# Moving a convolution behind a chain of triangular inverses in a two-block kernel

### What does this kernel compute?

```python
def second_block(x, mem, ...):
    h = rms_norm_2(x, norm_mix_g[l])
    p = h @ w_in[l]
    q, pc, pr = jnp.split(p, [ATT_WIDTH, ATT_WIDTH + 2 * CONV_WIDTH], axis=-1)
    mem_n = rms_norm_2(mem, norm_mem_g[l])
    o_att = memory_cross_attention(q, mem_n, w_mk[l], w_mv[l])
    o_conv = conformer_conv(pc, conv_w[l], ...)      # 31 taps, LayerNorm over 384 channels, silu
    o_rwkv = rwkv7_bidirectional(pr, ...)            # two scans over 256 tokens, 6 heads of 64, GroupNorm, gate
    x = x + jnp.concatenate([o_att, o_conv, o_rwkv], axis=-1) @ w_out[l]
    x = x + expert_choice_ffn(rms_norm_2(x, norm_ffn_g[l]), w_router[l], w_e_gate[l], w_e_up[l], w_e_down[l])
    return rms_norm_2(x, final_norm_g)
```

### What was edited?

The taps of the convolution are spread anew: rounds 0 to 16 do one each (round 0 two), rounds 17 to 21 the last 13. Its mean, variance and normalisation move from rounds 17 to 22 to rounds 21 to 23, behind the scans' outputs. `out_first` runs as one block in round 23: four PSUM banks of two column blocks, first the two attention terms of all, then the three convolution terms; its additions on VectorE come after the GroupNorm (round 28). GpSimd does its part of the GroupNorm ahead of the convolution's mix and into a tile of its own (`VW`). In the attention units the splitting of a gate slab (`cut`) is put directly behind the even units' exponentials (ScalarE) and score work (VectorE). The small second-block weights (`pack2`) are asked for by ScalarE in the MLP, and the copies that free their place wait for the attention's end only. At eight places products whose result nobody reads are added or resized (`warm`, `filling`).

```diff
@@ tensor @@
+                if s == 0:
+                    warm("warm_mg", 2)
...
-            warm("warm1", 7)
+            warm("warm1", 10)
...
+            warm("warm_mem", 5)
             two(mem_weigh, 2)
...
-            def out_first(c):
+            def out_first():
+
                 pe.wait_ge(*emptied("mem_mix"))
-                pe.wait_ge(*at("cv_pool", "mix"))
-                b = take(("xa", c))
-                dot(b[:, 0:256], [(wo2(k, c), MIX[:, k, :]) for k in range(5)]).then_inc(
-                    *(eat(("wo2", 0), ("xa", c)) if c == 7 else fin(("xa", c))))
+                got = [take(("xa", p)) for p in range(4)]
+                for ks in ((0, 1), (2, 3, 4)):
+                    if ks[0]:
+                        pe.wait_ge(*at("cv_pool", "mix"))
+                    for p in range(4):
+                        for j in range(2):
+                            for k in ks:
+                                z = e.matmul(got[p][:, j * 256:(j + 1) * 256], wo2(k, 2 * p + j), MIX[:, k, :],
+                                             start=(j + k == 0), stop=(j == 1 and k == 4))
+                        if ks[0]:
+                            z.then_inc(*(eat(("wo2", 0), ("xa", p)) if p == 3 else fin(("xa", p))))
...
-                if i == 17:
-                    b = take("cv_mean")
-                    for c in range(3):
-                        pe.wait_ge(*at("cv_dve", ("tap", 30, c)))
-                    dot(b[:, 0:256], [(ones, CA[:, c, :]) for c in range(3)]).then_inc(*fin("cv_mean"))
-                elif i == 19:
+                if i in (17, 18):
+                    warm(("warm_x", i), 2)
+                if i == 19:
                     sa(0, 0)
                     sa(0, 1)
-                    b = take("cv_var")
-                    pe.wait_ge(*at("cv_sq", 0))
-                    dot(b[:, 0:256], [(ones, CSQ[:, c, :]) for c in range(3)]).then_inc(*fin("cv_var"))
...
                     y_rest(0, 1)
+                    b = take("cv_mean")
+                    for c in range(3):
+                        pe.wait_ge(*at("cv_dve", ("tap", 30, c)))
+                    dot(b[:, 0:256], [(ones, CA[:, c, :]) for c in range(3)]).then_inc(*fin("cv_mean"))
                 elif i == 22:
...
                 elif i == 23:
                     y_rest(1, 0)
                     y_rest(1, 1)
-                if 23 <= i < 27:
-                    out_first(2 * i - 46)
-                    out_first(2 * i - 45)
+                    b = take("cv_var")
+                    pe.wait_ge(*at("cv_sq", 0))
+                    dot(b[:, 0:256], [(ones, CSQ[:, c, :]) for c in range(3)]).then_inc(*fin("cv_var"))
+                    out_first()
...
+            filling(5)
             b = take("aff")
...
-            warm("warm4", 14)
+            for r in range(4):
+                if r:
+                    pe.wait_ge(*at("topk", ("max", r)))
+                filling(2)
+            pe.wait_ge(*at("topk", "mask"))
+            filling(1)
             pe.wait_ge(*at("topk", "rank"))
...
-            warm("warm5", 4)
+            filling(3).then_inc(*out_of("idle"))
...
+                    if g == 3 and fh and k < 7:
+                        warm(("warm_end", k), 2)
@@ scalar @@
+                    if u % 2 == 0 and u:
+                        cut(9 + s)
+                    elif u == 15:
+                        cut(17)
                     if u % 2 == 0:
                         copy_out(("g", s), TH[:, 2 * s:2 * s + 2, :], two_blocks(("g", s)), ACT.Tanh, 0.5)
...
-                if u % 2 == 0 and 2 <= u <= 16:
-                    cut(9 + u // 2 if u < 16 else 18)
-                elif u == 15:
-                    cut(17)
+                if u == 16:
+                    cut(18)
...
             ac.wait_ge(*at("mask_pool", 0))
+            ac.wait_ge(*at("kv_pool", "k"))
+            ac.wait_ge(*at("kv_pool", "v"))
+            e.dma_start(packt[:, N0:PN], pack[:, N0:PN]).then_inc(loaded["pack2"][0], 16)
...
-                if i == 18:
+                if i == 22:
                     ac.wait_ge(*at("cv_dve", "centred"))
                     act(CSQ, CA, ACT.Square).then_inc(*mark("cv_sq", 0))
-                elif i == 20:
+                elif i == 23:
                     root("cv_var", CR, None)
-                elif i == 22:
                     ac.wait_ge(*at("cv_dve", ("ln", 2)))
                     act(CSQ, CA, ACT.Tanh, scale=0.5).then_inc(*mark("cv_sq", 1))
@@ vector @@
-                if i == 1:
-                    conv_tap(0)
-                elif 2 <= i < 17:
-                    conv_tap(2 * i - 3)
-                    conv_tap(2 * i - 2)
-                if i == 18:
+                for k in ((0, 1) if i == 0 else (i + 1,) if i < 17 else range(3 * i - 33, min(3 * i - 30, 31))):
+                    conv_tap(k)
+                if i == 22:
                     dv.wait_ge(*full("cv_mean"))
...
-                elif i == 20:
+                elif i == 23:
                     mean_eps("cv_var", CR, 1.0 / 384, 1e-5)
-                elif i == 21:
                     inverse("cv_var", CR)
...
-                if 23 <= i < 27:
-                    out_first(2 * i - 46)
-                    out_first(2 * i - 45)
+                if i == 28:
+                    for p in range(4):
+                        out_first(p)
@@ gpsimd @@
-            po.wait_ge(*eaten(("m2", 15)))
+            po.wait_ge(*full(("ya", 1)))
             e.tensor_copy(KH2, KH).then_inc(*mark("kv_pool", "k"))
...
+            for m in (1, 0):
+                group_norm(m)
             po.wait_ge(*at("cv_sq", 1))
             ts(CSQ, CSQ, 0.5, 0.5, MUL, ADD).then_inc(*mark("cv_pool", "sig"))
             po.wait_ge(*now("cv_pool"))
             tt(MIX[:, 2:5, :], CA, CSQ, MUL).then_inc(*mark("cv_pool", "mix"))
-            for piece in range(4):
-                for m in (1, 0):
-                    group_norm(m, piece)
```

More of the change, by code:

```diff
@@ L329, in build @@
         VB = [[region(kb + 1.5 * d, 6, 64) for d in range(2)] for kb in (48, 42)]
+        VW = region(48, 2, 384)
         NO = [[region(45 + 1.5 * q + 0.75 * d, 3, 64) for d in range(2)] for q in range(2)]
@@ L1201, in tensor, with filling @@
             ended["wo2", 2] = ended["wo2", 3]
+            def filling(n):
+                return dot(idle[:, 0:256], [(ident, constt[:, 0:256])] * n)
+            idle = take("idle")
+            filling(5)
             b = take("aff")
@@ L1214, in tensor @@
             x.then_inc(*fin("pos"))
-            warm("warm5", 4)
+            filling(3).then_inc(*out_of("idle"))
+            psum.give("idle")
             def gather(g):
@@ L1561, in two @@
                 f(h + 1)
-            ac.wait_ge(*at("kv_pool", "k"))
-            ac.wait_ge(*at("kv_pool", "v"))
-            e.dma_start(packt[:, N0:PN], pack[:, N0:PN]).then_inc(loaded["pack2"][0], 16)
             in_step(5)
@@ L1910, in vector @@
                         mod_out(1 + u // 8)
+                    if u % 2 == 0 and u:
+                        cut(9 + u // 2)
+                    elif u == 15:
+                        cut(17)
                 if 1 <= u <= 16 and (u - 1) % 2 == 0:
                     p_out(u - 1)
+                if u == 16:
+                    cut(18)
                 if u >= 2:
                     weigh_out(u - 2)
[L1915 to L1918, removed]
             dv.wait_ge(*emptied(("mt", 2)))
@@ L2204, in group_norm, with out_first @@
                     dv.wait_ge(*now("gn_dve"))
[L2205 to L2209, removed]
+                    tt(y, y, VW[:, m, :], ADD).then_inc(*mark("gn_dve", (m, "y")))
+            def out_first(p):
+                xs = X[:, 2 * p:2 * p + 2, :]
+                dv.wait_ge(*full(("xa", p)))
+                tt(xs, bank(("xa", p))[:, :].rearrange("p (j t) -> p j t", j=2), xs, ADD).then_inc(*out_of(("xa", p)))
             def out_rest(m, s):
@@ L2213, in out_rest @@
                 dv.wait_ge(*full(("x3", m, s)))
-                dv.wait_ge(*emptied(("xa", 2 * s)))
-                dv.wait_ge(*emptied(("xa", 2 * s + 1)))
+                dv.wait_ge(*emptied(("xa", s)))
                 tt(xs, bank(("x3", m, s))[:, 0:256].rearrange("p (j t) -> p j t", j=2), xs, ADD).then_inc(*out_of(("x3", m, s)))
@@ L2492, in gpsimd @@
             e.tensor_copy(VH2, VH).then_inc(*mark("kv_pool", "v"))
+            po.wait_ge(*eaten(("m2", 15)))
             for edge in (0, 257):
@@ L2545, in gpsimd, with group_norm @@
             tt(wr, wr, pk("nffn").unsqueeze(2).to_broadcast([128, 8, 16]), MUL).then_inc(*mark("wr", 0))
[L2548 to L2552, removed]
+            def group_norm(m):
+                vw = VW[:, m, :]
+                six_of = lambda v: v.rearrange("p (h d) -> p h d", h=6)
                 po.wait_ge(*emptied("bonus"))
                 po.wait_ge(*emptied(("vn", m)))
-                po.wait_ge(*y_full(0, 1))
-                po.wait_ge(*y_full(1, 1))
```

(9 more changed lines are left out.)

### What does the profiler show before the change?

How to read it: one execution, slowest core, us unless ns; L and a number is a source line. 1 busy time by engine, 2 the same in 40 slices (tenths; PEclk the granted TensorE clock), 3 DMA queues, 4 the chain that set the end, 5 groups by cost and what they waited for, 6 DMA issues and landing times.

```text
span 1206.6 us, 17940 instructions
## 1 busy us (share of the span) xinstructions
PE 998.3 (83%) x7930; PEld 694.6 (58%) x7930; DVE 471.5 (39%) x743; ACT 326.8 (27%) x512; POOL 95.2 (8%) x118
## 2 busy tenths in 40 slices
PE   5989998988899999999898989966666665667565
PEld 4789776788899999998875878511011110111011
DVE  3583333456666644478889444200000000000012
ACT  2532332333555533365443313100000000000002
POOL 0081200001000000101421030000000000000000
PEclk9999998989999999999899898987777877777876
DMA  9723465633355544443200078799999999999995
GB/s 388 315 75 121 185 249 209 237 146 141 133 177 188 194 176 175 175 164 116 106 3 3 2 300 363 322 421 421 421 421 421 422 421 421 422 421 421 421 422 223
DMA packets 43133, 312.60 MB, mean 259 GB/s; under 512 B 4784, under 2 KB 5040, under 8 KB 5552
## 3 DMA queue, kind: packets, MB, share of 16 engines
q1 hardware_dynamic: 42768, 309.89, 64.3%
q10 hardware_dynamic: 288, 1.57, 0.4%
HBM read 310.40 MB, written 1.05 MB: 258 GB/s over the span
## 4 chain that ended last, share of the span: by engine, by line
PE 52%; DMA 33%; DVE 9%; ACT 3%; issue 2%; POOL 1%; SPq 0%; DVEq 0%; ACTq 0%
PE bank L517 41%; DMA arena<-w_gu 11%; DMA ring<-w_gu 7%; DMA arena<-w_ed 4%; DMA ring<-w_ed 4%; PE bank L533 4%; DMA packt<-w_ed 2%; DVE arena L1760 2%; DMA packt<-w_gu 2%; PE bank L521 2%; PE bank L926 2%; DVE half L1752 2%; DVE arena L1752 2%; PE bank L701 1%; ACT arena L1307 1%
## 5 line engine op out<-in xcount | busy, mean ns | idle before, releaser
L517 PE MATMUL bank<-half 128*128 128x256 f32 x3328 | 418.4, 288 | 12.3 <-DVE half L1752 8.5
L517 PEld LDWEIGHTS bank<-half 128*128 128x128 f32 x3328 | 409.8, 195 | 25.7 <-issue 14.0
L1307 ACT ACTIVATE arena<-bank 128x512 f32<-128x512 f32 (+4 forms) x202 | 95.6, 515 | 573.4 <-PE bank L521 298.1
L533 PE MATMUL bank<-arena 128*32 128x512 f32 x968 | 163.6, 775 | 88.4 <-DMA arena<-w_gu 52.0
L1752 DVE TENSOR_TENSOR half<-ring,half 128x2048 fp32r<-128x2048 f32 x66 | 151.6, 2298 | 114.6 <-ACT half L1307 114.6
L533 PEld LDWEIGHTS bank<-arena 128*32 128x32 f32 x968 | 24.7, 122 | 209.0 <-DMA arena<-w_gu 113.7
L1307 ACT ACTIVATE half<-ring 128x2048 fp32r<-128x2048 f32 x66 | 125.7, 1906 | 52.6 <-PE bank L517 47.1
L533 PE MATMUL bank<-ring,arena 128*32 128x512 f32 x600 | 91.2, 709 | 35.0 <-DMA ring<-w_gu 23.7
L1752 DVE TENSOR_TENSOR arena<-bank,arena 128x256 f32<-128x256 f32 (+2 forms) x76 | 38.2, 504 | 183.1 <-PE bank L517 182.0
L1757 DVE TENSOR_SCALAR arena<-arena 128x256 f32<-128x256 f32 (+1 forms) x21 | 7.3, 356 | 244.3 <-ACT arena L1307 244.3
L517 PE MATMUL bank<-arena 128*128 128x64 f32 (+3 forms) x432 | 80.8, 349 | 11.2 <-ACT arena L1307 9.1
(11 more groups left out here) (152 smaller groups left out, 642.2 us busy)
## 6 DMA issues: line engine op xcount, KB each, us to landing
arena<-w_gu SPq DMA_DIRECT2D x80, 1024.0 KB, 26.7
arena<-w_ed SPq DMA_DIRECT2D x41, 1024.0 KB, 27.3
ring<-w_gu SPq DMA_DIRECT2D x33, 1024.0 KB, 27.0
ring<-w_m SPq DMA_DIRECT2D x32, 1024.0 KB, 4.8
ring<-w_ada SPq DMA_DIRECT2D x24, 1024.0 KB, 6.9
ring<-w_win SPq DMA_DIRECT2D x18, 1024.0 KB, 4.8
ring<-w_ed SPq DMA_DIRECT2D x18, 1024.0 KB, 26.9
ring<-w_gate SPq DMA_DIRECT2D x8, 1024.0 KB, 5.0
```

The lines of the kernel that those rows point to most:

```text
L517: x = e.matmul(dst, l, r, start=start and j == 0, stop=stop and j == last)
L533: x = e.matmul(b[32 * q:32 * q + 32, :], left[q], wv[:, q, :], start=(k == 0), stop=(k == 7), tile_position=(0, 32 * q))
L1307: return e.activation(dst, src, func, bias=bias, scale=scale)
```

### What were the times without the change?

| | before |
|---|---|
| median of three executions | 1208.72 us |
| the profiled execution | 1208.45 us |
| its span in the profile | 1206.6 us |
| TensorE busy | 998.3 us (83%) |
| VectorE busy | 471.5 us (39%) |
| ScalarE busy | 326.8 us (27%) |
| GpSimd busy | 95.2 us (8%) |
| read from HBM | 310.40 MB |
| mean granted TensorE clock | 0.895 |

### What did the forecast say?

The expert slab stream was taken to bound the end: 8.5 us from the rounds, less the costs behind them, moves the first slab from 759 to 752 us (minus 6.5 to 7); with 1.5 us upstream, 1200.5 us, range 1193 to 1208.

### Did it help?

Change in run time: -0.9%.

The kernel takes 1197.51 us (median of four, 1196.62 to 1198.37) against 1208.18 us before: ratio 0.991, 95% interval 0.9893 to 0.9927. The profiled execution of the changed kernel took 1196.62 us, its span is 1194.8 us. That is 10.7 us off by the medians, 11.8 us by the two spans.

What follows compares the result with a forecast made beforehand.

Steps and rivals of the forecast that it cites:

- What sets the end: Expert slab stream: its end follows when slab buffers empty; time saved before the first slab counts until 11 us slack is gone.
- Fewer taps in the rounds, 8.5 us: Nine rounds of the inverses, 620 to 660 us: one tap a round leaves, saving 8.5 us before TensorE's own work limits.
- the upper bound of 10.5 us: Same nine rounds: one tap of 1.17 us leaving each, 10.5 us at most.
- The moved taps hide behind the rounds, at a price of 0.5 us: Behind the rounds, VectorE busy 10.9 of 20 us: 13 moved taps, 15.2 us, nearly all hide; 0.5 us charged.
- The price behind the move: 12 us from variance to mix, 5 us of waiting, 3.7 us won back: After the scans: variance to mix 12 us, TensorE fills about 7, waits 5, wins back 3.7 us before the transposes.
- Upstream 1.5 us: Parts outside the convolution's move: gate slabs, small weights and filling products together give 1.5 us.
- The strongest way to the other side: TensorE's chain limits rounds at 4 us, gain 3 us; late mix starts stream at 717 us, kernel 1213 us; slower 0.09.

### Why was the prediction right, and where it was right for the wrong reason?

The time came out as forecast, 1197.5 us for 1200.5 in a range of 1193 to 1208, but not by its sum. The main cause of the 10.7 us is what the prediction gave 1.5 us to, the parts outside the convolution's move: with the move taken back and everything else of the change kept, the kernel took 1198.8 us against 1208.3, 9.5 us less than before. The convolution's move, forecast at 6.5 to 7 us, brought nothing when made alone: 1209.6 against 1208.7 us, ratio 1.0004 with an interval of 0.9984 to 1.0025. One term too high and one too low made up for each other, and that the total fits is luck.

- *What sets the end.* Right. The prediction said that the end follows the moment when the stream of expert slabs can run on: the first slab used by TensorE or, if that comes later, the buffers full after the stream's start. The first slab came 9.9 us earlier, the last slab 9.4 us, and the stream, starting at about 705 instead of 702 us, no longer idles. It read the pause of before as 748 to 759 us; the slices of transfers show it at 750 to 761. Its length of 11 us, on which the sum rests, is right.
- *Fewer taps in the rounds, 8.5 us.* Right, and a little small: with the move alone the stretch from the first product of the rounds to the last step of the inverses fell from 78.7 to 68.6 us, 10.1 us. That is close to the upper bound of 10.5 us; TensorE, which was to stop it short, was then busy 19 of 20 us.
- *The moved taps hide behind the rounds, at a price of 0.5 us.* This is the step that failed. The prediction counted VectorE's free time there and overlooked that the change puts GpSimd's GroupNorm into the same stretch. Ten tap instructions had a median of 1.13 us there instead of 0.48, VectorE released the scans' state late, and TensorE, kept waiting 2.0 us, then ran at a granted clock of 0.50: 78 products took 14.4 to 14.5 us instead of 9.5. Moving only GpSimd's GroupNorm behind the convolution's result (the mix, for which the stream waits) shows the price: with it the whole changed kernel fell from 1197.5 to 1191.2 us, its last slab coming 5.6 us earlier as its mix came 5.5 us earlier, and the kernel before with the convolution's move alone fell from 1209.6 to 1199.2 us. In the traces of that last pair the price is 8.5 us: 2.1 from the end of the inverses to the first product that needs the scans' state (10.6 against 8.6 us), and 6.4 from there to the first product that needs the mix (33.7 against 27.3 us), of which 5.1 is the one run of 78 products at the lower clock.
- *The price behind the move: 12 us from variance to mix, 5 us of waiting, 3.7 us won back.* Sized high in its parts: from the variance's end to the first product that needs the mix the changed kernel took 9.0 us (694.2 to 703.2 us), TensorE's listed wait for the mix is 2.2 us, and the transposes follow the output product at once, as forecast. The net was right: the prediction's three terms behind the rounds (0.5, 5 and 3.7 won back) come to 1.8 us, and with no slow taps the traces show 1.9.
- *Upstream 1.5 us.* The mis-sized term. In the profiled executions the rounds began 5.7 us earlier; that start scatters by up to 4.4 us between executions of kernels that are the same up to there, but the four kernels with all of the upstream parts lie at 588.6 to 591.9 us and the three without any at 594.3 to 598.7. The gate slabs' splitting alone, put on the kernel before, brought 4.5 us (ratio 0.9953, 0.9937 to 0.9969): with it TensorE's waits on ScalarE in the attention units fell from 7.0 to 3.2 us by the list of waits from 170 to 290 us, and the granted clock from 180 to 260 us rose from 0.89 to 0.94.
- *The unread products in the choice of tokens and at the end* had no term of their own. From TensorE's first product behind the router to the first slab it took 16.1 us before, at a granted clock of 0.81, and the chain there went through TensorE alone; in the changed kernel that chain goes through VectorE's choice, at a clock of 1.00, and the stretch between the transposes and the first slab is 1.9 us shorter (33.2 against 35.2 us). Behind the last slab it took 11.6 instead of 14.0 us, but this can't be put down to the unread products there: without them the changed kernel took 12.4 us for it, and the kernel before with the convolution's move alone, which has none, 11.6. Without them the changed kernel took 1200.6 us, which the intervals do not separate from 1197.5. What part each of these small insertions has in the 9.5 us was not run singly and stays open.
- *The strongest way to the other side*, rounds shortened by only 4 us because TensorE limits them, and a late mix, did not happen: the rounds were shortened in full. The loss came from GpSimd's GroupNorm, which the sum left out.

### What carries over to other kernels?

Work moved into an engine's free time must be checked against what every other engine does in that stretch, and above all against what the same change puts there; busy shares of the kernel before can't show it. A delay of a few microseconds ahead of a dense run of products can cost more in the clock of that run than in itself (2.1 against 6.4 us here; both went when the one GroupNorm moved, and they were not separated further). And a total that fits is no evidence for its terms: taking back the headline part left 9.5 of 10.7 us in place, so undo and do alone before crediting a part.

### What did the runs show of the hardware that was not expected?

- VectorE's tap instructions (scalar-tensor-tensor, three inputs in SBUF, 128 x 256) and GpSimd's tensor-tensor (128 x 384) hold each other up: the tap instruction took 1.13 instead of 0.48 us, GpSimd's first instruction 4.41 us where it takes 0.83 with no taps beside it, and not a single tap instruction took over 0.49 us in the same stretch once GpSimd was elsewhere. The Trainium skill, page "SBUF — State Buffer", section "Who interferes with whom", says that a VectorE instruction with two SBUF inputs contends with a GpSimd instruction that reads SBUF, because its second input comes through a shared read interface; the trace agrees, with 1.13 against 0.48 us. Of VectorE's two-port modes the same section of the Trainium skill says that the engine which comes first blocks the other for a whole instruction; no run here shows whether the taps run in such a mode. The slow tap instructions, each about as long as one GpSimd instruction (1.06 us) and a little more, would fit that; that tap instructions standing back to back at full speed (0.48 us each) stretched GpSimd's first instruction over 4.41 us is beyond one blocked instruction.
- The lower clock lasted longer than the wait that preceded it: in the changed kernel TensorE was fully busy from 675 to 685 us, and the granted clock was 0.50 and 0.69 in those two stretches of 5 us. It fell after TensorE had been busy 3.86 and 4.09 of 5 us; with GpSimd's GroupNorm moved away TensorE was busy 5.00 of 5 us from 665 to 685 us, and the clock stayed at 1.00.
